# Splitting layer 1's latent merge, output, norm and query stages into two halves of tokens

**Profile.** One profiled execution on the slowest core, in us unless ns is written; L12 is line 12 of the kernel. 1 busy time (PEld: TensorE's weight loads), 2 busy tenths in 40 slices (PEclk: granted clock), 3 DMA queues, 4 the chain that ended last, 5 costly groups with the idle time before them and its releaser, 6 DMA issues.

```text
span 4637.3 us, 43874 instructions
## 1 busy us (share of the span) xinstructions
PE 3857.5 (83%) x11544; PEld 1856.0 (40%) x11544; DVE 3066.3 (66%) x6695; ACT 1539.2 (33%) x4165; POOL 1983.9 (43%) x1618
## 2 busy tenths in 40 slices
PE   5799789979988888888787788999997777777776
PEld 3675444434433333444352354444442222222222
DVE  8737888786576666655666778771557666666654
ACT  1212232203344444443333232221334333333333
POOL 0001556502354444433444434550345555555663
PEclk8799889989999999999999899999999999999999
DMA  8663879957999999999998767982699999999997
GB/s 319 229 207 103 301 280 396 350 203 282 370 414 398 409 412 409 416 415 411 411 391 360 282 206 247 347 327 86 270 367 418 410 421 421 419 413 412 421 413 308
DMA packets 278455, 1585.52 MB, mean 342 GB/s; under 512 B 31296, under 2 KB 38976, under 8 KB 130112
## 3 DMA queue, kind: packets, MB, share of 16 engines
q0 software_dynamic: 229344, 1394.71, 75.2%
q1 hardware_dynamic: 44256, 183.81, 10.6%
q10 hardware_dynamic: 4608, 4.20, 0.3%
HBM read 1577.87 MB, written 4.72 MB: 341 GB/s over the span
## 4 chain that ended last, share of the span: by engine, by line
PE 37%; DMA 28%; DVE 12%; issue 9%; POOL 6%; ACT 4%; DVEq 3%; ACTq 1%; POOLq 0%; SPq 0%
PE pair L796 35%; DMA uvbuf<-in_expert_uv,idx_lat 19%; POOL uvbuf L768 4%; DMA uvbuf_slot<-in_expert_uv,idx_lat 3%; DMA uvbuf_low<-in_expert_uv,idx_lat 2%; POOL uvbuf_slot L768 2%; DVE uvbuf L1750 2%; DVE acc L1799 1%; DVE products L1501 1%; DVE modw L1501 1%; DMA vbuf_ctx<-in_expert_v,idx_ctx 1%; DVE ubuf_ctx L1750 1%; PE pair L932 1%; ACT diag L1184 1%; PE pair L937 1%
## 5 line engine op out<-in xcount | busy, mean ns | idle before, releaser
L796 PE MATMUL pair<-uvbuf,diag 128*128 128x512 f32 x3240 | 1561.0, 617 | 373.4 <-ACT diag L1184 372.2
L768 POOL DMA_INDIRECT uvbuf<-in_expert_uv,idx_lat x810 | 1055.6, 1303 | 1136.2 <-PE pair L796 824.3
L1750 DVE CUSTOM_DVE_ANT_0 uvbuf<-hT,uvbuf 128x1024 f32<-128x1024 f32 x593 | 725.7, 1225 | 559.0 <-DMA uvbuf<-in_expert_uv,idx_lat 546.6
L796 PEld LDWEIGHTS pair<-uvbuf,diag 128*128 128x128 f32 x3240 | 581.9, 193 | 1262.5 <-issue 1249.3
L1184 ACT ACTIVATE gel_lat<-araw_lat 128x1 f32<-128x1 f32 x1024 | 206.1, 201 | 1300.5 <-DVE araw_lat L1750 1297.8
L796 PE MATMUL pair<-hT,slot 128*128 128x512 f32 (+1 forms) x2048 | 576.8, 440 | 19.5 <-DVE hT L1483 12.5
L742 POOL DMA_INDIRECT ubuf_ctx<-in_expert_u,idx_ctx x256 | 293.1, 1145 | 470.3 <-DVE araw L1750 292.2
L1184 ACT ACTIVATE diag<-cst,coef_lat 128x128 f32<-128x128 f32 x1024 | 411.1, 401 | 223.5 <-PE pair L796 158.5
L796 PEld LDWEIGHTS pair<-hT,slot 128*128 128x128 f32 x2048 | 317.6, 195 | 275.5 <-issue 263.3
L796 PE MATMUL pair<-uvbuf_slot,diag 128*128 128x512 f32 x656 | 320.0, 615 | 93.3 <-ACT diag L1184 92.8
L1750 DVE CUSTOM_DVE_ANT_0 uvbuf<-xnat,uvbuf 128x1024 f32<-128x1024 f32 x217 | 265.3, 1224 | 194.1 <-DMA uvbuf<-in_expert_uv,idx_lat 192.3
(11 more groups left out here) (325 smaller groups left out, 3775.7 us busy)
## 6 DMA issues: line engine op xcount, KB each, us to landing
slot<-in_w_query SPq DMA_DIRECT2D x32, 1024.0 KB, 5.0
modw<-in_w_mod_turned POOLq DMA_DIRECT2D x28, 1024.0 KB, 6.0
slot<-in_w_qk SPq DMA_DIRECT2D x16, 1024.0 KB, 6.6
slot<-in_w_v SPq DMA_DIRECT2D x16, 1024.0 KB, 6.0
slot<-in_w_r SPq DMA_DIRECT2D x16, 1024.0 KB, 7.2
wraw<-in_w_zg SPq DMA_DIRECT2D x32, 512.0 KB, 6.6
wraw<-in_w_zf SPq DMA_DIRECT2D x32, 512.0 KB, 6.7
wraw<-in_w_gla_out SPq DMA_DIRECT2D x32, 512.0 KB, 6.8
```

The lines of the kernel that those rows point to most:

```text
L768: pool.indirect_dma_start(uv[buffer][:, :, :].rearrange("p a d -> p (a d)"), None, uv_rows, bass.IndirectOffsetOnAxis(ap=peer[LAT].idx[:, ...
L796: return pe.matmul(out, lhsT, rhs, start=first, stop=last)
L1750: v.tensor_tensor_reduce(rows_of, x, rows_of, 1.0, 0.0, ALU.mult, ALU.add, result).then_inc(done, 1)
```

**Timings so far.**

| what | value |
|---|---|
| time, median of 3 runs | 4638.35 us (4637.11 to 4640.95) |
| the profiled execution's own time | 4639.04 us |
| its span | 4637.3 us |
| mean granted TensorE clock | 0.953 |
| TensorE (PE) busy | 3857.5 us, 83% |
| VectorE (DVE) busy | 3066.3 us, 66% |
| ScalarE (ACT) busy | 1539.2 us, 33% |
| GpSimd (POOL) busy | 1983.9 us, 43% |
| bytes moved | 1585.52 MB, mean 342 GB/s |
| share of the gathers (q0) of 16 DMA engines | 75.2% |

**Task.**

```python
D_MODEL, DEPTH, SEQ, DEC_SEQ = 1024, 2, 128, 512
PEER_HEADS, PEER_NKEYS, PEER_DQ, PEER_TOPK = 8, 128, 256, 16
# end of the token mixer
merged = jax.nn.sigmoid(z_gla) * y_gla + jax.nn.sigmoid(z_four) * y_four   # four products per 128 columns
x = x + g1 * (merged @ w_out)
h = _rmsnorm(x, norm2[l]) * (1 + sc2) + sh2
# _peer(h, ...)
qry = (x @ w_query).reshape(n, PEER_HEADS, 2, PEER_DQ // 2)
s = jnp.einsum('nhpd,hpkd->nhpk', qry, sub_keys)        # then top 16 of 128 x 128 sums, idx and softmax w
a = jax.nn.gelu(jnp.einsum('nd,nhkd->nhk', xb, expert_u[ib]))
out = jnp.einsum('nhk,nhkd->nd', wb * a, expert_v[ib])
```

**Modification.** Layer 1's latent tokens are split into tiles 0 and 1 (part 0) and tiles 2 and 3 (part 1); layer 0 and the context keep one part. Merge, output, norm and queries of part 0 run first, with 256 columns. Those of part 1 are planned between the expert sums of tiles 0 and 1, from banks and SBUF space of their own, and load the merge, output and query weights a second time (4 x 4.19 MB, 2.10 MB, 8.39 MB, and 1.05 MB of sub-keys). Gather buffers in layer 1 were 7 at first and 11 from place 64; they are 5, then 9 from place 176 and 13 from place 240. The latent sub-keys are loaded by SyncE and no longer by GpSimd, in a ring of four. Finished tiles are copied into `hT` and no longer into the score area. The lines of layer 0 are otherwise reordered little.

```diff
-PAIRS = 6
-JOINED = ((), ((0, 1), (64, SLOTS)))
+PAIRS = (6, 5)
+JOINED = ((), ((176, 4), (240, SLOTS)))
+SC_SLOT = ((0, 1, 2, 3), (0, 1, 0, 2))
+KEY_RING = 4
+SPLIT = [[[(0, 1)], [(0, 1)]], [[(0, NT[1])], [(0, 2), (2, 4)]]]
...
-            order += [("z", l, s, z, i) for z in range(KC) for i in range(4)]
-            order += [("out", l, s, c) for c in range(KC)]
-            order += [("query", l, s, h) for h in range(PH)]
+            for g in parts(l, s):
+                order += [("z", l, s, g, z, i) for z in range(KC) for i in range(4)]
+                order += [("out", l, s, g, c) for c in range(KC)]
+                order += [("query", l, s, g, h) for h in range(PH)]
...
+WHOLE = PartTimes(MERGE_US, 5.6, 574.0, 6.0, 624.0)
+FIRST = PartTimes(MERGE_US, 3.2, 506.0, 3.6, 537.0)
+SECOND = PartTimes(0.0, 9.0, 262.0, 8.0, 328.0)
+SECOND_AT = 72.0
+SECOND_QUERIES_AT, SECOND_QUERY = SECOND_AT + 352.0, 15.0
...
-LAT_PLACE, LAT_AT, LAT_CHOOSE, LAT_CHOOSE_PACE = 2.6, 80.0, 52.0, 1.2
+LAT_PLACE, LAT_AT, LAT_CHOOSE, LAT_CHOOSE_PACE = 2.6, (80.0, 50.0), (52.0, 24.0), 1.2
...
+            b.parts = [[bank[:, 0:n] for bank in b.all]]
+            if s == LAT:
+                b.parts = [[ps[i][:, 0:2 * P] for i in range(2, 8)],
+                           [ps[i][:, 0:2 * P] for i in (4, 5, 6, 7, 1)]]
...
-                    if (p, SLOTS) in JOINED[l]:
-                        hold(pool, s_qm, 2 * (2 * l + LAT + 1) * PH)
+                    if l > 0 and p == JOINED[l][0][0]:
+                        hold(pool, s_x1[LAT], mixed_through(l + 1, LAT))
+                    if l > 0 and p == JOINED[l][1][0]:
+                        hold(pool, s_qm, 2 * LAST * PH)
...
+            def mix_part(l, s, g, at):
+                banks, a, times = part_banks(l, s, g), area[s], part_times(l, s, g)
+                nb, c0, n, i0 = len(banks), tiles(l, s, g)[0] * P, width(l, s, g), 2 * l + s
+                own = slice(c0, c0 + n)
...
+                            if g > 0:
+                                pe.wait_ge(s_sc, 2 * queries_before(l, s, g))
+                                pe.wait_ge(s_xnc, l * (NT[0] + NT[1]) + NT[0] + tiles(l, s, g)[0])
...
-            weave(latent_queries(1), latent_sums(1), last_norm(CTX, clock(330.0, 1.5)))
+            weave(latent_queries(1, 0), mix_part(1, LAT, 1, clock(SECOND_AT, 1.0)), latent_queries(1, 1), latent_sums(1),
+                  last_norm(CTX, clock(CTX_LAST_AT, 1.5)))
```

More of the change, by code:

```diff
@@ L67, with parts, tiles, part_of @@
 U_RING, V_RING = 4, 4
-PAIRS = 6
-JOINED = ((), ((0, 1), (64, SLOTS)))
+PAIRS = (6, 5)
+JOINED = ((), ((176, 4), (240, SLOTS)))
+SC_SLOT = ((0, 1, 2, 3), (0, 1, 0, 2))
 DIAGS = 2
 ARAWS = 8
+KEY_RING = 4
+SPLIT = [[[(0, 1)], [(0, 1)]], [[(0, NT[1])], [(0, 2), (2, 4)]]]
+GROUPS_IN_TIME = [(l, s, g) for l in range(DEPTH) for s in range(2) for g in range(len(SPLIT[s][l]))]
+GROUP = {what: n for n, what in enumerate(GROUPS_IN_TIME)}
+PART_NO = {what: n for s in range(2) for n, what in enumerate([w for w in GROUPS_IN_TIME if w[1] == s])}
+def parts(l, s):
+    return range(len(SPLIT[s][l]))
+def tiles(l, s, g):
+    return SPLIT[s][l][g]
+def part_of(l, s, t):
+    return [g for g in parts(l, s) if tiles(l, s, g)[0] <= t < tiles(l, s, g)[1]][0]
+def width(l, s, g):
+    return (tiles(l, s, g)[1] - tiles(l, s, g)[0]) * P
+def part_columns(l, s, g):
+    return slice(COLS[s].start + tiles(l, s, g)[0] * P, COLS[s].start + tiles(l, s, g)[1] * P)
+def mixed(l, s, g):
+    return PART_NO[l, s, g] * KC
+def mixed_through(l, s):
+    return sum(len(SPLIT[s][i]) for i in range(l)) * KC
+def norm_no(l, s, g):
+    return sum(1 + len(SPLIT[s][i]) for i in range(l)) + (0 if g is None else 1 + g)
+def queries_before(l, s, g):
+    return GROUP[l, s, g] * PH
+LAST = len(GROUPS_IN_TIME)
 LAG = 2 * GS
@@ L194, with __init__, z, part_times @@
 HEAD_US = 92.0
-FOURIER_US, MERGE_US, MERGE_Z_US, OUT_US, OUT_C_US, NORM2_US = 384.0, 412.0, 20.0, 574.0, 6.0, 624.0
+FOURIER_US, MERGE_US = 384.0, 412.0
+class PartTimes:
+    def __init__(self, merge, product, out, chunk, norm):
+        self.merge, self.product, self.out, self.chunk, self.norm = merge, product, out, chunk, norm
+    def z(self, z, i):
+        return self.merge + (3.571 * z + i) * self.product
+WHOLE = PartTimes(MERGE_US, 5.6, 574.0, 6.0, 624.0)
+FIRST = PartTimes(MERGE_US, 3.2, 506.0, 3.6, 537.0)
+SECOND = PartTimes(0.0, 9.0, 262.0, 8.0, 328.0)
+SECOND_AT = 72.0
+FIRST_EXPS_AFTER, UNITS_OF_FIRST = 5, PH // PART
+SECOND_QUERIES_AT, SECOND_QUERY = SECOND_AT + 352.0, 15.0
+def part_times(l, s, g):
+    if len(SPLIT[s][l]) == 1:
+        return WHOLE
+    return FIRST if g == 0 else SECOND
 def head_us(h):
@@ L203, with lat_place, query_us, score_us @@
 CTX_HEAD = 8.0
-LAT_PLACE, LAT_AT, LAT_CHOOSE, LAT_CHOOSE_PACE = 2.6, 80.0, 52.0, 1.2
+LAT_PLACE, LAT_AT, LAT_CHOOSE, LAT_CHOOSE_PACE = 2.6, (80.0, 50.0), (52.0, 24.0), 1.2
 LATE_HEADS, LATE_US, LATE_PACE = 4, 84.0, 18.0
[L208 to L225, removed]
+FIRST_QUERY = 7.0
+def lat_place(l, p):
+    return LAT_AT[l] + LAT_PLACE * p
+def query_us(l, g, h, j):
+    if len(SPLIT[LAT][l]) == 1:
+        return 17.0 * h if h < LATE_HEADS else LATE_US + LATE_PACE * (2 * (h - LATE_HEADS) + j)
+    return FIRST_QUERY * (h + 0.5 * j) if g == 0 else SECOND_QUERIES_AT + SECOND_QUERY * (h + 0.5 * j)
+def score_us(l, g, h):
+    if len(SPLIT[LAT][l]) == 1:
+        return query_us(l, g, h + 1, 0) + 14.0 if h + 1 < LATE_HEADS else max(72.0, query_us(l, g, h, 1) + 10.0)
+    pace = FIRST_QUERY if g == 0 else SECOND_QUERY
+    return query_us(l, g, h, 1) + (0.6 if (g, h) == (0, 1) else 1.4) * pace
+def natural_us(l, t):
+    g = part_of(l, LAT, t)
+    if t == 0:
+        return score_us(l, g, PART - 1) + (1.0 if len(SPLIT[LAT][l]) == 1 else -1.0)
+    return score_us(l, g, PH - 1) + 4.0 + 3.0 * (t - tiles(l, LAT, g)[0])
 def unit_piece(u):
@@ L240, with lat_added @@
 EXP_AFTER = {exp_place(u): u for u in range(1, len(UNITS[LAT]))}
-def lat_added(p):
-    return lat_place(p) + 3.0
+def lat_added(l, p):
+    return lat_place(l, p) + 3.0
 def pair_plan(l):
-    free, before, plan = [(n, None) for n in range(PAIRS)], PAIRS, []
+    free, before, plan = [(n, None) for n in range(PAIRS[l])], PAIRS[l], []
     for p in range(NT[LAT] * PICKS):
@@ L412, in mix_area @@
         a.lrT = place(f"lrT_{tag}", [2 * LOWRANK, n], at=g)
[L413 to L424, removed]
-        return a
-    area = [mix_area(CTX), mix_area(LAT)]
+    def context_mix_area():
+        n, nt, a, g = TP, NT[CTX], Area(), [zone]
+        heads_area(a, CTX, g)
+        assert g[0] - zone <= 17408, g[0] - zone
+        a.uT = place("uT_ctx", [P, GROUPS, n], at=[zone + 17408])
+        a.rs = place("rs_ctx", [P, n], at=[zone + 19456])
+        g = [zone + 19456]
+        a.sg = [[place(f"sg{i}_ctx", [P, n], at=g) for i in range(2)]]
+        a.oT = place("oT_ctx", [P, KC, n], at=[zone + 20480])
+        a.fourT = place("fourT_ctx", [P, GROUPS, n], at=[zone])
+        a.ab = place("ab_ctx", [P, nt, GROUPS, 2, P], at=[zone + 2048])
+        a.table = place("table_ctx", [P, TABLE_W[CTX]], at=[zone + 6144])
+        a.mT = [place("mT_ctx", [P, KC, n], at=[zone + 2048])]
+        a.part_rs = [a.rs]
+        a.end = zone + 25600
+        return a
@@ new lines, in latent_mix_area @@
+    def latent_mix_area():
+        n, nt, a, g = TS, NT[LAT], Area(), [zone + 16384]
+        a.oT = place("oT_lat", [P, KC, n], at=[zone])
+        heads_area(a, LAT, g)
+        assert g[0] - zone <= 73728, g[0] - zone
+        a.uT = place("uT_lat", [P, GROUPS, n], at=[zone + 73728])
+        a.rs = place("rs_lat", [P, n], at=[zone + 81920])
+        g = [zone + 81920]
+        a.sg = [[place(f"sg{i}_lat", [P, n], at=g) for i in range(2)],
+                [place(f"sg{i}_second", [P, 2 * P], at=[zone + 66080 + 1024 * i]) for i in range(2)]]
+        a.fourT = place("fourT_lat", [P, GROUPS, n], at=[zone + 16384])
+        a.ab = place("ab_lat", [P, nt, GROUPS, 2, P], at=[zone + 24576])
+        a.table = place("table_lat", [P, TABLE_W[LAT]], at=[zone + 40960])
+        a.mT = [place("mT_lat", [P, KC, n], at=[zone + 24576]), place("mT_second", [P, KC, 2 * P], at=[zone + 74272])]
+        a.part_rs = [a.rs, place("rs_second", [P, 2 * P], at=[zone + 68128])]
+        a.end = zone + 86016
+        return a
@@ L428, in build, with chooser_area @@
+    area = [context_mix_area(), latent_mix_area()]
+    last_rs = (area[LAT].part_rs[1][:, 0:TP], area[LAT].rs[:, :])
     mrow = place("mrow", [2, WCOLS], at=[area[CTX].end - 1024])
[L431 to L434, removed]
+    def chooser_area(a, tag, at):
         a.hot = place(f"hot_{tag}", [P, HH, TOPK, TOPK], at=at)
@@ L448, in peer_area, with context_peer_area @@
         a.bsum = place(f"bsum_{tag}", [P, HH], at=at)
-        q = at if queries_at is None else queries_at
-        a.qry = [place(f"qry{i}_{tag}", [P, 2, N[s]], at=q) for i in range(2)]
-        a.skT = [place(f"skT{i}_{tag}", [P, 2, P], at=q) for i in range(2)]
```

(174 more changed lines are left out.)

336 lines of the change are left out of this document (178 added, 158 removed).

**Outcome.** Change in run time: -0.3%.

The kernel after the change takes 4626.2 us (median) against 4639.38 us for the one before, timed beside it: ratio 0.997, 95% interval 0.9958 to 0.9981, so about 13 us faster. One of its seven runs took 15773 us and is left out of the ratio as a slow one.

A forecast was written before the change was run, and what follows sets the result against it. TensorE was taken to bound layer 1's end until the first latent gather, DMA engines afterwards. Starting 118 us earlier, less 68 for the second load, left about 50; less 25 of lost pace, 25 remained: 4614 us, between 4582 and 4658.

The forecast's parts named there:

- The path before the first gather: Layer 1's end, latent merge to first latent gather: halving TensorE's work there puts that gather at about 3168 us, 118 earlier.
- the context gathers: Before layer 1's queries: sharing full DMA engines with weights, they can't end much before 3130 us, and first queries wait.
- two half-width query heads: Between context gathers and first latent gather: with a choice of 18 us, they put that gather at about 3168 us.
- a choice as long as before (18 us): Just before the first latent gather: choosing takes 18 us, unchanged, so that gather starts at about 3168 us.
- The price: After the first latent gather: 68 us for the second load and 25 us of lost pace, set against 118 us.
- the bytes of the second load: In layer 1's latent gather stage: 28.3 MB at 416 GB/s take 68 us of full DMA engines.
- lost pace: In layer 1's latent gather stage: 25 us lost with five buffers for seven and products of several microseconds between places.
- TensorE's 590 us: First 190 or so latent places: sums of 369 us plus about 220 us of part 1 matmuls and remaining part 0 queries.
- 565 us of bytes: First 190 or so latent places: the time the DMA engines need for those places and the weights.
- five buffers with blocks of products between the places: In layer 1's latent gather stage: five buffers for seven, products of several microseconds between places; counted within 25 us lost.
- The way to a slower kernel: Part 1's stage, bound by TensorE and five buffers, falls to about 3.4 us a place: about 4668 us; slower had chance 0.22.

**Why the prediction came out on the right side, and which of its steps failed.**

**The measured outcome and its main cause.** The kernel became 13 us faster (ratio 0.997). Half the merge and query work ahead of the first latent gather lets that gather start at 3193.5 us in place of 3286.3, 92.8 us earlier. From there to the end it takes 1435.8 us in place of 1351.0, so 84.8 us are given back. Two causes in a row give most of them back: the ring of five gather buffers, and behind it the second load of weights. With eight buffers from the first place, and as many matmuls and bytes as in the change, the kernel took 4595.38 us, ratio 0.9911 or 27 us less, and the DMA engines went from 385 to 415 GB/s between 3200 and 3700 us. With 23.6 of the 28.3 MB of the second load left out as well it took 4564.26 us, ratio 0.9841, another 32 us less. The kernel before, with nothing changed but its ring (five buffers up to place 176 and seven up to 240, where it has seven up to 64 and then eleven), became 59 us slower. So 59 of the 84.8 us have a run that takes them away; the other 26 have none. Part of them may be the 4.7 MB of the load that were left in (an estimate of 11 us at 416 GB/s), the rest stays open.

**The path before the first gather: right in its limits, wrong in its end.** The prediction held that the context gathers, which share full DMA engines with the weights, would end by about 3130 us and hold the queries back. They ended at 3129, and queries began at 3141. The step that failed is the next: two half-width query heads "and a choice as long as before (18 us)" were to put the first gather at about 3168 us; it came at 3193.5. About 11 us of that are the norm between the context's end and the queries, for which the prediction has no term, and 13.9 us are in the choice: VectorE had the indices by 3178 us, then waited for ScalarE's exponentials, which stand behind the copies of six query heads in ScalarE's order (VectorE's and ScalarE's records after the change; idle time in brackets):

```profile
3192.01 0.18 DVE L1961 TENSOR_REDUCE bsum_lat<-best_lat 128x2 f32<-128x32 f32 x1 [13.89 <-ACT best_lat L1362]
```

```profile
3191.26 0.60 ACT L1362 ACTIVATE sc_lat<-pair 128x512 f32<-128x512 f32 x1 [0.57 <-PE pair L934]
3191.76 0.22 ACT L1362 ACTIVATE best_lat<-best_lat 128x32 f32<-128x32 f32 x1
```

In the profiled executions of four kernels that leave this stretch as it is, the first gather came 3 to 5 us sooner, at 3188.7 to 3190.6 us, so that much of the miss is one execution's.

Even the quantity was the wrong one. With the exponentials two heads earlier the first gather started at 3171.2 us, 22.3 us earlier (13.6 by the edit, 8.7 because the queries began so much earlier in that execution), and the kernel took 4620.37 us, ratio 0.9974, no better than the change: after five gathers the ring was full, and the sixth waited 22.7 us for TensorE, which came to its first sum only behind its query heads. What starts the stage is the first buffer freed, not the first gather issued. By that count too the stage starts some 92 us sooner: the first gather into a freed buffer goes out at 3208.4 us, before at 3300.1.

**The price: right in sum, wrong in parts.** The prediction charged 68 us for the bytes of the second load and 25 us for lost pace, 93 together; 84.8 were measured from the first gather on. But it took the two as separate costs that add. They bind one behind the other: 23.6 MB of the load taken away brought 8 us under five buffers, with intervals that overlap, and 32 us under eight, clear of the noise.

**TensorE and the ring named in one breath.** For the lost pace the prediction gave two reasons, TensorE's 590 us in a stage that needed 565 us of bytes, and five buffers with blocks of products between the places. The first was wrong: with three quarters of part 1's matmuls left out the kernel took 4621.2 us, ratio 0.9969, nothing gained. 90% busy was no limit there. Its sum was off as well: by the prediction's own figures 190 places (1290 us for 512) and 68 us of weights come to 547 us, not 565. The second was right. But the prediction compared the five buffers with seven, where the kernel before has eleven from place 64 on, and 25 us is just 590 less 565, so that three more buffers gave back 27 is luck. The way to a slower kernel that the prediction named, 3.4 us a place, didn't come: the pace was 3.16 us.

So the forecast of 4614 us lies 17 us under the profiled execution (4631.2 us) and 12 under the median (4626.2): the first gather was forecast 25 us too early, and the price 8 us too high. That the two partly cancel is luck too.

**What the Trainium skill says to it.** The Trainium skill, Perfetto Trace Analysis, Identifying the Most-Contended Engine, advises judging DMA by HBM utilization and not by the engines' occupancy, which it calls misleading with 16 DMA engines. The trace agrees: the busy share reads 0.97 at 385 GB/s and 0.96 at 354, and 1.01 at 415; the GB/s show the lost pace, the share almost hides it. The Trainium skill, DMA: Bandwidth & Descriptors, Anatomy of one DMA, fits one transfer from GpSimd as 2.0 us plus bytes over 436 GB/s; by it a gather of 1.05 MB alone is estimated at 4.4 us. In the trace before the first gather, with the next ones issued from 1.3 us behind it on, took 5.51 us to land; in the stream of the change, with five buffers, the median was 8.7 us. The measured figures decide here: a gather in a stream takes longer than that estimate.

**What to carry to other kernels.**

When work is moved under a stream of gathers, count what it takes from the stream's buffers before counting its bytes and its matmuls: the buffers of a ring are shared between gathers in flight (landing time over pace) and buffers held by the engines behind them, here an estimate of 2.8 and 2.2 with five buffers, too few for the full rate. Eight were enough; six and seven were not run beside this work. Costs of a stage that bind one behind the other don't add; take away the first, and only then the next shows. And the start of a stage is the first buffer that comes free, which the order of the consuming engine sets, not the first transfer issued.

**What the runs showed of the hardware that was not expected.**

The DMA engines' busy share hardly falls when too few gathers are in flight: with five buffers and most of the second load left out it read 0.96 at 354 GB/s, in the kernel before with five buffers 0.92 at 355, where the same engines moved 418 GB/s at 1.01.

With eight buffers in place of five a gather took 15.8 us to land in place of 8.7, and yet 170 in place of 158 went through in 500 us. But the landing time by itself does not tell a good stream: with eight buffers and most of the second load left out it was 9.2 us, and 180 went through. And at the full rate it grows with the ring: in the kernel before, with eleven buffers and 417 GB/s between 3550 and 4050 us, it was 22.1 us. (Count and median us to landing, with eight buffers and the cut load from 3300 to 3700 us, then before.)

```profile
uvbuf<-in_expert_uv,idx_lat POOLq DMA_INDIRECT x87, 9.2
```

```profile
uvbuf<-in_expert_uv,idx_lat POOLq DMA_INDIRECT x109, 22.1
```
